# An inference step on one core: where and how the adaLN modulation is computed, two normalisation stages and the final stage rewritten

**Trace summary.** The page is one execution under the profiler, slowest core; times in us unless marked ns, Lnnn a source line. Parts: engine busy times, 40 slices in busy tenths (PEclk is TensorE's granted clock), DMA queues, the critical chain, the costliest instruction groups (busy, mean ns, idle before and its releaser), DMA issues. The chain is left out here.

```text
span 4544.6 us, 60064 instructions
## 1 busy us (share of the span) xinstructions
PE 3734.0 (82%) x23374; PEld 3291.9 (72%) x23374; DVE 1270.7 (28%) x2053; ACT 1114.7 (25%) x2340; POOL 300.4 (7%) x412
## 2 busy tenths in 40 slices
PE   7879977753596699999959999777779659999994
PEld 1169856643444699999959999666764459999993
DVE  0031125546624300000022111277762330000001
ACT  0131115544411112111142111244431111211112
POOL 0000013410000000000000000000000000000000
PEclk9889988876696799999979999888889679999997
DMA  9712120002142378777852221111104238877783
GB/s 325 257 57 91 49 66 17 17 7 93 43 176 79 134 277 291 268 262 277 293 170 71 92 83 47 71 52 52 55 26 176 79 132 279 284 274 260 278 293 107
DMA packets 324979, 677.21 MB, mean 149 GB/s; under 512 B 20033, under 2 KB 43234, under 8 KB 324826
## 3 DMA queue, kind: packets, MB, share of 16 engines
q1 hardware_dynamic: 294668, 571.49, 34.7%
q0 software_dynamic: 27696, 103.06, 8.2%
q10 hardware_dynamic: 2498, 1.03, 0.1%
HBM read 592.29 MB, written 83.76 MB: 149 GB/s over the span
## 5 line engine op out<-in xcount | busy, mean ns | idle before, releaser
L1881 PE MATMUL ps<-moe_xT,weights 128*128 128x144 f32 x8192 | 1020.0, 287 | 7.0 <-DVE moe_acc L2001 3.7
L1881 PEld LDWEIGHTS ps<-moe_xT,weights 128*128 128x128 f32 x8192 | 1013.2, 191 | 9.4 <-issue 5.3
L1905 PE MATMUL ps<-moe_hid,weights 128*128 128x144 f32 x4096 | 510.3, 287 | 1.4 <-DVE moe_hid L1988 1.4
L1905 PEld LDWEIGHTS ps<-moe_hid,weights 128*128 128x128 f32 x4096 | 503.4, 190 | 4.4 <-DVE moe_hid L1988 1.9
L1988 DVE TENSOR_TENSOR moe_hid<-moe_silu,ps 128x144 f32<-128x144 f32 x256 | 77.9, 304 | 1376.8 <-ACT moe_silu L1952 1376.8
L1952 ACT ACTIVATE moe_silu<-ps 128x144 f32<-128x144 f32 x256 | 74.3, 290 | 932.4 <-PE ps L1881 932.4
L1584 PE MATMUL ps<-weights,hT 128*128 128x512 f32 x576 | 264.2, 620 | 20.7 <-DVE out_tmp L1611 16.3
L599 PE MATMUL ps<-in_c_h_hi,in_c_w_hi 128*128 (+1 forms) x768 | 261.4, 340 | 13.5 <-DVE weights_lo L570 11.7
L599 PE MATMUL ps<-hT_lo,in_c_w_hi 128*128 (+1 forms) x768 | 259.8, 338 | 0.0
L599 PE MATMUL ps<-in_c_h_hi,weights_lo 128*128 (+1 forms) x768 | 257.6, 335 | 0.0
L1584 PEld LDWEIGHTS ps<-weights,hT 128*128 128x128 f32 x576 | 113.3, 199 | 162.7 <-issue 139.9
(11 more groups left out here) (395 smaller groups left out, 5400.1 us busy)
## 6 DMA issues: line engine op xcount, KB each, us to landing
weights<-in_w_gate_e SPq DMA_DIRECT2D x64, 2048.0 KB, 8.6
weights<-in_w_up_e SPq DMA_DIRECT2D x64, 2048.0 KB, 14.0
weights<-in_w_down_e SPq DMA_DIRECT2D x64, 2048.0 KB, 10.1
weights<-in_w_ada SPq DMA_DIRECT2D x24, 2048.0 KB, 7.8
weights<-in_w_in_c SPq DMA_DIRECT2D x10, 2048.0 KB, 8.6
feature_rows<-in_c_stage SPq DMA_DIRECT2D x96, 192.0 KB, 1.9
weights<-in_w_in_ab SPq DMA_DIRECT2D x7, 2048.0 KB, 7.7
token_rows<-in_ab_stage SPq DMA_DIRECT2D x36, 256.0 KB, 2.0
```

What stands on the lines that cost most here:

```text
L1881: mm = pe.matmul(K.ps[:, a:a + CAP], K.W[:, slot, k, col:col + P], xT[:, k, :], start=(k == 0), stop=(k == KT - 1))
L1905: mm = pe.matmul(K.ps[:, DN[dt % 2]:DN[dt % 2] + CAP], K.W[:, slot, k, col:col + P], hid[:, k, :], start=(k == 0), stop=(k == KT - 1))
```

**Old kernel.**

| what | value |
|---|---|
| median of 3 runs | 4553.69 us (4553.04 to 4555.96) |
| profiled execution | 4546.27 us, of which the span 4544.6 us |
| PE busy | 3734.0 us (82%) |
| DVE / ACT / POOL busy | 28% / 25% / 7% |
| mean granted TensorE clock | 0.896 of 2.4 GHz |
| DMA | 677 MB, 149 GB/s over the span |

**Reference program.**

```python
def adaln(cond, w, b):
    return jnp.split(jax.nn.silu(cond) @ w + b, 6, axis=-1)

def modulate(h, shift, scale):
    return h * (1.0 + scale[:, None, :]) + shift[:, None, :]

    for l in range(DEPTH):
...
        sh1, sc1, gt1, sh2, sc2, gt2 = adaln(cond, w_ada[l], b_ada[l])
        h = modulate(rms_norm(x, g_norm[l, 0]), sh1, sc1)
...
        x = x + gt1[:, None, :] * mix
        h = modulate(rms_norm(x, g_norm[l, 1]), sh2, sc2)
        x = x + gt2[:, None, :] * expert_choice_moe(h, w_router[l], w_gate_e[l], w_up_e[l], w_down_e[l])
    return rms_norm(x, g_final), even_out, odd_out
```

**Change tried.** The 24 modulation pieces are split into 4, 12 and 8. The first four (shift and scale of layer 0's first normalisation) are computed inside the new `stage_norm(K, 0)`, the next twelve in `stage_gates`, the last eight in layer 0's `stage_route`, where they pass through two buffers of their own instead of the ring. The ring's order and its slot numbers follow; of the twelve, four are loaded ahead during `stage_project` and eight in `stage_gates`, where the two pieces of the output projection are now loaded too.

A product is now written for column groups: the stationary operand is 128 x 32 (two conditions, the rest zero), and the eight slices go to four groups of 32 PSUM partitions, two slices to each. ACT copies all 128 x 512; four matmuls with a 128 x 2 matrix of ones at the right places (`sum4`) add the groups and turn them. The bias and scales move to POOL. `stage_norm` and `stage_final` load all nine tiles at once, on SP's queue and, from layer 1 on, half on POOL's; the inverse root is POOL's (`pow`); and PE transposes four tiles into a whole bank, which ACT or DVE evicts as 128 x 512. The lambda row is loaded in `stage_attention`.

```diff
-    out = [cols(d["w_ada"][l], c) for l in range(DEPTH) for c in range(12)]
+    out = ada[:ADA_FIRST] + [cols(d["w_in_ab"][0], c) for c in AB_FEATURE + AB_TOKEN] + ada[ADA_FIRST:ADA_FIRST + ADA_GATES]
...
+ADA_FIRST, ADA_GATES = 4, 12
...
+def ada_turn(K, pe, s, ada, i):
...
+    pe.wait_ge(s["ada_rows"], i + 1)
...
+    for ft in range(4):
+        mm = pe.matmul(to[:, ft * STREAMS:(ft + 1) * STREAMS], ada.rows[:, i % 2, ft * P:(ft + 1) * P], ada.sum4[:], start=True, stop=True)
...
+def ada_tensor(K, pe, s, ada, i, w, used):
+    if i >= 2:
+        pe.wait_ge(s["ada_rows"], i - 1)
+    to = ada.rows_ps(K, i)
+    for k in range(KT):
+        g = 32 * (k % 4)
+        mm = pe.matmul(to[g:g + 32], K.condT[:, k, :], w[:, k], start=(k < 4), stop=(k >= 4))
+    mm.then_inc(used, 1)
+    if i:
+        ada_turn(K, pe, s, ada, i - 1)
...
+def ada_scalar(K, act, s, ada, i, sem, count):
+    act.wait_ge(sem, count)
...
+    act.copy(ada.rows[:, i % 2], ada.rows_ps(K, i)).then_inc(s["ada_rows"], 1)
+    if i:
+        ada_columns(K, act, s, ada, i - 1)
...
+def ada_pool(K, pool, s, ada, q0, scales, gate_layer):
+    pool.wait_ge(s["ada_cols"], ada.n)
...
+        pool.wait_ge(s["ada_gate_out"], 1)
+        for r in range(STREAMS):
+            pool.dma_start(K.gate1_rows[gate_layer, r].rearrange("(k p) -> k p", p=P), ada.gate[:, r * P:(r + 1) * P]).then_inc(s["ada_kept"], 16)
+        pool.wait_ge(s["ada_kept"], 32)
...
@@ stage_norm @@
+    GROUPS_T = [(0, 4), (4, 4), (8, 1)]
+    ACT_K = [(6, 7), (5, 6, 7), (4, 5, 6, 7)]
...
+                    for n in range(2):
+                        load_piece(K, sp, n)
+                    for t in range(4):
+                        load_x(t)
+                    for n in range(2, ADA_FIRST):
+                        load_piece(K, sp, n)
+                    for t in range(4, NT):
+                        load_x(t)
+                    for n in range(ADA_FIRST, ADA_FIRST + SLOTS):
+                        load_piece(K, sp, n)
...
@@ stage_gates, sync @@
+                    for n in range(AT_ADA + 4, AT_ADA + ADA_GATES):
+                        load_piece(K, sp, n)
                     sp.wait_ge(s["rows_ready"], 1)
...
+                for n in range(AT_OUT[0], AT_OUT[0] + 2):
+                    load_piece(K, sp, n)
...
@@ stage_route, tensor @@
+                if late:
+                    pe.wait_ge(s["xp_out"], GROUPS)
+                    for i in range(ADA_LATE):
+                        pe.wait_ge(s[f"late{i % 2}"], 16 * (i // 2 + 1))
+                        ada_tensor(K, pe, s, ada, i, wl[:, i % 2], s["ada_product"])
+                    ada_turn(K, pe, s, ada, ADA_LATE - 1)
+                    ada_gate_turn(K, pe, s, ada, 1)
                 pe.wait_ge(s["picked"], 1)
...
@@ stage_route, sync @@
+                    if i >= 2:
+                        sp.wait_ge(s["ada_product"], i - 1)
+                    sp.dma_start(wl[:, i % 2], K.late_pieces[i]).then_inc(s[f"late{i % 2}"], 16)
...
@@ stage_final @@
+                for t in range(0, NT, 2):
+                    sp.dma_start(xt[:, t], K.xres[t * P:(t + 1) * P, :]).then_inc(s[f"x_in{t}"], 16)
+                for t in range(NT):
+                    sp.wait_ge(s["y"], t + 1)
...
+                    sp.dma_start(dst, xt[:, t]).then_inc(s["stored"], 16)
```

More of the change, by code:

```diff
@@ new lines, in ada_gate_turn, with ada_gate_copy, rms_factors @@
+def ada_gate_turn(K, pe, s, ada, l):
+    pe.wait_ge(s["ada_added"], 2)
+    a = ada.bank * PIECE
+    for r in range(STREAMS):
+        mm = pe.transpose(K.ps[0:KT, a + r * P:a + (r + 1) * P], K.ada[:, r, l * 48 + 16:l * 48 + 24], K.c("ident"))
+    mm.then_inc(s["ada_gate"], 1)
+def ada_gate_copy(K, act, s, ada):
+    act.wait_ge(s["ada_gate"], 1)
+    a = ada.bank * PIECE
+    act.copy(ada.gate[:], K.ps[0:KT, a:a + STREAMS * P]).then_inc(s["ada_gate_out"], 1)
+def rms_factors(pool, s, stat, half_down, t):
+    pool.wait_ge(s["sumsq"], t + 1)
+    pool.sem_inc(s["order"], 1)
+    pool.tensor_scalar(stat[:, 1, t:t + 1], stat[:, 0, t:t + 1], 1.0 / D, EPS, ALU.mult, ALU.add).then_inc(s["mean"], 1)
+    pool.wait_ge(s["mean"], t + 1)
+    pool.tensor_tensor(stat[:, 2, t:t + 1], stat[:, 1, t:t + 1], half_down, ALU.pow).then_inc(s["root"], 1)
@@ L202, in stage_adaln @@
-        rows = ctx.enter_context(nc.sbuf_tensor("gate_rows", [KT, DEPTH * STREAMS * P], F32))
+        s = K.sems(f"norm{l}", *[f"x_in{t}" for t in range(NT)], "sumsq", "half", "mean", "root", "scaled", "turned",
+                   "act_evac", "dve_evac", "order", "par", "consts", "later", "silu", "pack", *ADA_SEMS)
+        xt = ctx.enter_context(nc.sbuf_tensor(f"nx{l}", [P, NT, D], F32))
+        junk = ctx.enter_context(nc.sbuf_tensor(f"njunk{l}", [P, 2, D], F32))
+        stat = ctx.enter_context(nc.sbuf_tensor(f"nstat{l}", [P, 3, NT], F32))
@@ L214, in _ @@
             @block.gpsimd
             def _(pool):
[L216 to L222, removed]
+                if l:
+                    for t in range(1, NT, 2):
+                        pool.dma_start(xt[:, t], residual(K, l, t, t // NS)).then_inc(s[f"x_in{t}"], 16)
@@ L228, in _ @@
[L228 to L240, removed]
@@ new lines, in _ @@
+                for t in range(NT):
+                    if l == 0 and t == 4:
+                        for i in range(2, ADA_FIRST):
+                            ada_scalar(K, act, s, ada, i, K.w_used, i + 1)
+                        ada_columns(K, act, s, ada, ADA_FIRST - 1)
+                    act.wait_ge(s[f"x_in{t}"], 16)
+                    if t > 1:
+                        act.wait_ge(s["sumsq"], t - 1)
+                    act.activation(junk[:, t % 2], xt[:, t], ACT.Square, accum_out=stat[:, 0, t:t + 1]).then_inc(s["sumsq"], 1)
@@ L243, in _ @@
+                if l == 0:
+                    act.wait_ge(s["later"], 32)
+                    act.wait_ge(s["ada_added"], 6)
+                for g in range(3):
+                    for k in ACT_K[g]:
+                        act.wait_ge(s["turned"], 4 + 8 * (g - 1) + k + 1 if g else 4)
+                        evac(s["act_evac"], g, k, lambda out, x, scale, shift: act.activation(
+                            out, x, ACT.Identity, bias=shift, scale=scale))
             @block.tensor
             def _(pe):
-                def product(q, bank, turn):
-                    pe.wait_ge(s["copied"], q + 1)
-                    pe.wait_ge(K.w_loaded[bank], turn * 16 + 16)
-                    for k in range(KT):
-                        mm = pe.matmul(K.ps[0:STREAMS, bank % 2 * PIECE:(bank % 2 + 1) * PIECE], condT[:, k, :], K.W[:, bank, k],
-                                       start=(k == 0), stop=(k == KT - 1))
-                    mm.then_inc(K.w_used, 1)
@@ L266, in _ @@
[L266 to L278, removed]
@@ L281, in _ @@
             @block.vector
             def _(dve):
[L283 to L299, removed]
@@ new lines, in scale_tile @@
+                def scale_tile(t):
+                    dve.wait_ge(s["root"], t + 1)
+                    dve.tensor_scalar(xt[:, t], xt[:, t], stat[:, 2, t:t + 1], None, ALU.mult).then_inc(s["scaled"], 1)
+                for t in range(4):
+                    scale_tile(t)
+                if l == 0:
+                    dve.wait_ge(s["ada_added"], 6)
+                left = list(range(4, NT))
+                for g in range(3):
+                    for k in range(KT):
+                        if k in ACT_K[g]:
+                            continue
+                        dve.wait_ge(s["turned"], 4 + 8 * (g - 1) + k + 1 if g else 4)
+                        evac(s["dve_evac"], g, k, lambda out, x, scale, shift: dve.tensor_scalar(
+                            out, x, scale, shift, ALU.mult, ALU.add))
+                        if left:
+                            scale_tile(left.pop(0))
@@ L650, in stage_attention @@
                    "k_hi", "k_split", "q_hi", "q_split", "scored", "maxed", "expd", "tiny", "mixed", "turned", "tr_free", "av",
-                   "raw_out", "squared", "scaled", "lam_steps", "lam_e", "lam_ps", "kept", "order", "norm")
+                   "raw_out", "squared", "scaled", "lam_in", "lam_steps", "lam_e", "lam_ps", "kept", "order", "norm")
         q, k, v = sb("q", [P, NT, P]), sb("k", [P, NK, P]), sb("v", [P, NK, P])
@@ L1684, in _ @@
                     sp.dma_start(came[:], K.picks.rearrange("k (g p) -> p k g", p=P)).then_inc(s["p_in"], 16)
+                if late:
+                    for i in range(2, ADA_LATE):
+                        load_late(i)
             @block.gpsimd
@@ L1711, in _ @@
                     ins.then_inc(s["xp_out"], 1)
+                if late:
+                    for i in range(ADA_LATE):
+                        ada_scalar(K, act, s, ada, i, s["ada_product"], i + 1)
+                    ada_columns(K, act, s, ada, ADA_LATE - 1)
+                    ada_gate_copy(K, act, s, ada)
             @block.vector
```

352 lines of the change are left out of this document (181 added, 171 removed).

**Outcome.** The edit saved 4.8% of the run time.

The changed kernel takes 4329.7 us (median of 4 runs, 4325.7 to 4333.5) beside 4553.4 us of the kernel before on the same chip: ratio 0.952, interval 0.950 to 0.953, 224 us less. The prediction was 4353 us with a range of 4318 to 4415, and 201 us less. The profiled execution took 4329.95 us, its span 4328.3 us, 216.3 us less than the span of before.

The account below looks back on a forecast made before the run. PE was taken to bound the start's modulation, DVE the gates stage and the end of layer 0's route stage. The terms -201 + 4 + 31 + 1 + 12 - 21 - 27 = -201 us gave 4353 us, range 4318 to 4415.

Parts of the forecast that it names:

- The price of a product: Each modulation product: only neighbouring records overlap, 4.0 us, between bounds of 1.8 and 7.1; a piece costs PE 4.9 us.
- the rival in which all four groups overlap: Products: a piece costs PE 2.7 us, the DMA decides the gates stage (64 us, +18), route +3; 4329 us; chance 0.20.
- Gates stage, +31: Gates stage: PE ends last, its last product at 63 us, then transposes and POOL's gate write; 77 us, +31.
- Route stage, +12: Layer 0's route stage: eight late products outlast DVE's chain, with a 9 us tail; end at 1526 against 1513.9, +12 us.
- The pairs of loads: Route stage: with two buffers each load waits for the product two before, so loads come in pairs of 12.5 us.
- Start, -201: Start to the project stage's first cast: 33 us of loads, then a chain of steps, to 61.5 us; gain 201 us.
- the gate weights: Project stage: its small gate weights land later behind the ring pieces in flight; cost 0 to 11 us, 4 taken.
- the mLSTM's first convolution: Stage after the gates: the two output pieces, loaded last, may meet its first loads; 0 to 11 us, 1 taken.
- the lambda row: Attention's start: the row's load is covered, since DVE, done with lambda, waits 7.8 us more for the queries.
- the normalisation: Layer 1's normalisation stage: nine tiles loaded together within 14 us; 31 of the 52 us remain, -21.
- the final stage: Final stage: loads and stores need 27 us, DVE's nine products end at 26, last store 4 more; 31 of 58, -27.
- the rivals at half clock: Products at half clock: with overlap 9.7 us a piece, 4445 us, chance 0.06; serial 15.8 us, 4593 us, chance 0.03.

Follow-up runs that it names:

- e6: The changed kernel with three of the six ring pieces of the projection issued in the projection's own stage, after its gate weights landed: 4328.0 us.
- e7: The changed kernel with the first gates turned after the gates stage's sixth product and written to DRAM there, not at the stage's end: 4326.5 us.
- e10: The changed kernel as it is, run again with no edit: 4330.5 us, ratio 0.953 to the kernel before.

**Why the prediction was right, and where not.**

**The price of a product failed.** "I take a value between, and assume this": 4.0 us, two records at a time. It was 1.92, next to the lower bound of 1.8 that stood there. The mechanism is that of the rival in which all four groups overlap, which had a chance of 0.20. That its time, 4329 us, is the measured one is partly luck: its sum is -225, and the span fell by 216.3, with gates +18 against +20.8, route +3 against +8.3 and the attention's +4.2; the 7 us between profile and median before the change make up for it. The argument against it (the records of one group are written back to back) was about the written order, and the run with another order shows that it doesn't count. The low end should have been taken: nothing in the trace of before spoke for the rule in between.

**Gates stage, +31 predicted, +20.8 measured: the wrong bound.** PE was to end last, with the last product at 63 us; the loads did, at 49.6 (48 by the working). The tail was 15.3 us where 14.2 were taken: the write of POOL took 7.2 in place of 4.8, the transposes less. The rival's 64 us is 2.8 below the measured 66.8.

**Route stage, +12 and +8.3.** The pairs of loads were right: the eighth product started 43.5 us after the gathered rows, 44.5 predicted for its load. Two errors nearly cancel in it: each pair's first load took 8.0 to 9.1 us from issue to landing where 7.5 were taken, and the products in front of them 2.7 to 3.7 us where 5 were taken with the turn. The shorter last product and a tail of 8 in place of 9 us make the difference.

**Start, -201 and -201.8, partly by luck.** The loads were right (33 us for 11.5 MB; the fourth product starts at 33.8). The chain behind them, 28 us in the working, took 23: it ended at 57.0 in place of 61. What ended the stage was SP's issue of the ring pieces, a queue that the working had not followed to its end. Two errors met. The same run with two groups (cast at 60.56 again) shows that the price of the product, 2 us more or less, didn't matter in this stage.

**Right as worked out:** the gate weights (+3.8 for +4, a value chosen between 0 and 11), the mLSTM's first convolution (0.3 us later, 1 taken), the lambda row (DVE waits 6.6 us for the queries, had 7.8), the normalisation (29.2 us from first load to cast, 31 predicted), the final stage (30.2 and 31). The clock was 0.78 in the gates stage's window and 0.63 in the route stage's, not 0.50, and the rivals at half clock (9.7 and 15.8 us a piece) are far from the 2.8 to 5.5 us measured.

**Not in the prediction:** the attention was 4.2 us longer in this trace. Its code is the same, the granted clock in its last 59 us was 0.89 where it was 0.93 before. In the traces of e6 and e7 it has 0.93 and takes 358.2 and 358.9 us, in e10 0.89 and 362.4, with the same code. What decides between them stays open. And 8 of the 23 us of error come from the scaling: the profiled execution of before was 7 us below the median of its runs, the one of after was at its median, so that the difference in the profile's own time (4345 predicted, 4330 measured) is 15 us. Of these the gates stage has 10.2 and the route stage 3.7; the attention took 4.2 back.

**What to carry to other kernels.**

Small-output products in column groups cost the records of one group here, in both orders that were tried; price them so, and then ask the DMA whether it can feed them. Follow every queue to the end of its stage: two of the three new stage ends here were an issue (SP's pieces) or a write (POOL's gate rows), not a computation. Work moved under another engine's chain was free only where its loads could run ahead: in the route stage one more buffer made the difference between 8 us and nothing.

**What the runs showed of the hardware that was not expected.**

- Doubling PE's work in a stage that waits for loads cost 3 us for 15.5 us more of products (45.3 us in place of 29.8): PE's waits took most of it in, at a granted clock of 1.00. The serial products of one group likewise took 7.05 us, full clock, from the third to the twelfth. The Trainium skill (TensorE: Matmul & The Clock Gate, What's actually happening) says that the throttled state is the default and activity releases it. These two traces agree; the router of before, busy for 30.7 of 31 us at 0.50, does not.
- SP's issue of a 2 MB piece is itself held while earlier pieces are being moved, and holds whatever SP has to do next, a barrier too. The eight issues of the gates stage (33.6 us) took 0.4 and 0.6 us, then 3.4 to 6.2 each behind two or more pieces on their way; in the route stage, behind one at most, each took 0.4.
